# TensorE waits once for the low halves of two pieces, or of both units of a load

**Profiler page.** One profiled execution on the slowest core, in us unless ns is written; L12 is line 12 of the kernel. 1 busy time (PEld: TensorE's weight loads), 2 busy tenths in 40 slices (PEclk: granted clock), 3 DMA queues, 4 the chain that ended last, 5 costly groups with the idle time before them and its releaser, 6 DMA issues. The chain is left out here.

```text
span 1961.1 us, 23708 instructions
## 1 busy us (share of the span) xinstructions
PE 1835.9 (94%) x8301; PEld 1332.2 (68%) x8301; DVE 1407.9 (72%) x2115; ACT 1031.0 (53%) x1597; POOL 100.4 (5%) x98
## 2 busy tenths in 40 slices
PE   7998999999999999999999988897899999999994
PEld 6887777777888777777755445554788666665662
DVE  5988555455698855546657976425999998999993
ACT  5644555444564455544532112203888877778871
POOL 1000000000000000000003201000000100000001
PEclk9999999999999999999999989998999999999997
DMA  7544444345554444434555422233999999999993
GB/s 236 172 140 145 135 129 119 119 120 178 168 172 141 147 132 121 126 119 143 173 161 159 130 87 96 86 111 118 363 380 375 388 415 408 416 417 416 415 405 110
DMA packets 134229, 411.33 MB, mean 210 GB/s; under 512 B 16316, under 2 KB 18108, under 8 KB 107232
## 3 DMA queue, kind: packets, MB, share of 16 engines
q1 hardware_dynamic: 128912, 405.47, 58.8%
q0 software_dynamic: 5200, 4.36, 0.8%
HBM read 406.55 MB, written 12.66 MB: 214 GB/s over the span
## 5 line engine op out<-in xcount | busy, mean ns | idle before, releaser
L1248 DVE TENSOR_TENSOR w_lo<-w_raw,w_hi 128x1024 fp32r<-128x1024 f32 x344 | 413.3, 1217 | 246.2 <-ACT w_hi L2235 226.0
L2235 ACT CAST w_hi<-w_raw 128x1024 fp32r<-128x1024 f32 x266 | 277.5, 1047 | 165.8 <-PE bank L713 156.9
L711 PE MATMUL bank<-w_hi,h_hi 128*128 128x512 f32 x800 | 326.7, 408 | 14.4 <-DVE w_lo L1248 13.7
L713 PE MATMUL bank<-w_hi,h_lo 128*128 128x512 f32 x800 | 315.2, 394 | 0.0
L712 PE MATMUL bank<-w_lo,h_hi 128*128 128x512 f32 x800 | 314.8, 393 | 0.0
L711 PEld LDWEIGHTS bank<-w_hi,h_hi 128*128 128x128 f32 x800 | 151.8, 190 | 51.0 <-issue 14.2
L713 PEld LDWEIGHTS bank<-w_hi,h_lo 128*128 128x128 f32 x800 | 152.0, 190 | 33.7
L2406 ACT ACTIVATE r<-bank,small 128x256 f32<-128x256 f32 (+1 forms) x152 | 63.9, 425 | 205.9 <-DVE small L1251 205.9
L712 PEld LDWEIGHTS bank<-w_lo,h_hi 128*128 128x128 f32 x800 | 152.4, 191 | 28.9
L762 PE MATMUL bank<-w_raw,h_all 128*128 128x512 f32 (+1 forms) x320 | 142.4, 601 | 1.1 <-DVE h_all L1248 1.1
L1248 DVE TENSOR_TENSOR w_lo<-r,w_hi 128x1024 fp32r<-128x1024 f32 x106 | 125.1, 1217 | 0.2 <-ACT w_hi L2532 0.2
(11 more groups left out here) (421 smaller groups left out, 3464.2 us busy)
## 6 DMA issues: line engine op xcount, KB each, us to landing
w_raw<-in_w_in SPq DMA_DIRECT2D x236, 512.0 KB, 3.7
r<-in_w_gate SPq DMA_DIRECT2D x70, 1024.0 KB, 7.3
w_raw<-in_w_down SPq DMA_DIRECT2D x70, 1024.0 KB, 7.3
r<-in_w_up SPq DMA_DIRECT2D x35, 1024.0 KB, 9.4
w_raw<-in_w_up SPq DMA_DIRECT2D x35, 1024.0 KB, 9.0
w_raw<-in_w_proj SPq DMA_DIRECT2D x48, 512.0 KB, 3.7
w_raw<-in_w_out SPq DMA_DIRECT2D x24, 512.0 KB, 4.1
w_raw<-in_w_mem_kv SPq DMA_DIRECT2D x8, 512.0 KB, 4.6
```

Source lines behind the costliest of these rows:

```text
L711: e.matmul(out_, sh, mh, start=first, stop=False, skip_group_check=shared)
L713: return e.matmul(out_, sl, mh, start=False, stop=last, skip_group_check=shared)
L1248: o.did(v.tensor_tensor(out_, a, b, op), sem, value)
L2235: a.copy(halves(n)[0], raw_of(n)).then_inc(w_hi, 1)
```

**Starting point.**

| | before |
|---|---|
| median of 3 runs (lowest to highest) | 1963.55 us (1963.31 to 1967.39) |
| profiled execution: its time / its span | 1963.26 us / 1961.1 us |
| TensorE matmul busy | 1835.9 us (94%) |
| VectorE busy | 1407.9 us (72%) |
| ScalarE busy | 1031.0 us (53%) |
| 0 to 950 us (the layers): TensorE / VectorE busy | 914.2 / 631.8 us |
| 1450 to 1900 us (experts): TensorE / VectorE busy | 434.7 / 417.9 us |
| 1450 to 1900 us: DMA share in its three stretches of 150 us | 0.99, 1.01, 1.01 |

**Computes.**

```python
for layer in range(DEPTH):                        # DEPTH = 2
    h = rms_norm(x, norm_w[layer])
    proj = jnp.einsum('bsd,de->bse', h, w_in[layer])
    ...
    branch = jnp.einsum('bsiw,iwd->bsid', ys, w_proj[layer])
    g = jax.nn.sigmoid(gates.reshape(b, s, N_BRANCH, d) + gate_bias[layer])
    x = x + jnp.einsum('bsd,de->bse', jnp.sum(g * branch, axis=2), w_out[layer])
...
for e in range(N_EXPERTS):                        # 32 experts, top 2
    hid = jax.nn.silu(t @ w_gate[e]) * (t @ w_up[e])
    out = out + combine[:, e:e + 1] * (hid @ w_down[e]).astype(F32)
```

**Modification.** In the layers TensorE waits at each even piece until the low halves of that piece and of the next are made, and not at all at an odd piece. In the experts it waits at the first unit of a load until the low halves of both units are made, and not at the second. The order of the work of every engine stays as it is.

```diff
             def next_piece():
                 n = n_piece[0]
                 n_piece[0] += 1
-                e.wait_ge(w_lo, n + 1)
+                if n % 2 == 0:
+                    e.wait_ge(w_lo, min(n + 2, n_halved))
                 return (n,) + halves(n)
...
                         else:
-                            e.wait_ge(m_lo, halved_before[u] + 1)
+                            if u % 2 == 0:
+                                e.wait_ge(m_lo, halved_before[u + 2])
                             hi, lo = unit_halves(halved_before[u])
```

**Forecast.** TensorE was taken to bound the layers, transfers the experts. From 1963.55 us, a likely zero gain (at most 3.2 us) and longer stalls of 1 to 4 us, about 2 us net, gave 1965.5 us, range 1960.5 to 1973.

**After the run.** Slower: a run takes 0.68% more time than it did.

The kernel became slower: 1978.7 us median of 5 runs (1974.44 to 1982.06) against 1963.55 us before (1963.29 to 1967.39 in 5 runs), a ratio of 1.0068 with a 95% interval of 1.0054 to 1.0082. The profiled execution took 1976.89 us with a span of 1974.8 us.

A forecast was written before the change was run, and what follows sets the result against it.

The forecast's parts named there:

- the size of a stall: Layers: a stall on an even piece grows by up to 1.2 us; half of 7 stalls gives 4.2 us, about 2 us net.
- how many: Layers: TensorE already waited for low halves 7 times, 14.6 us in all; half fall on even pieces, plus a few near misses.
- a few near misses: Layers: a few places where the low half came just in time become stalls; no separate size given.
- The premise that VectorE normally stands ahead: Layers: VectorE makes a low half in 1.18 us and normally stands two or three pieces ahead, so the added need is mostly met.
- Met waits are free: Layers and experts: a wait already met costs nothing visible, at most 0.01 us, so dropping them more likely gains zero.
- The counter-case of the prediction: TensorE's sequencer: met waits cost some 20 ns each, giving back 4 to 5 us, 1959 us; faster by over 0.2% had chance 0.13.
- The experts' time: Experts: transfers are the limit; at the load read, the change costs and gains nothing.
- the waits for w_down: Experts: TensorE's 14.5 us of waits there are for w_down, not for low halves.
- low halves made 4 us ahead: Experts: both low halves of the load begun at 1710.39 us were done at 1706.21 us, 4 us early.
- the bound on the gain: Layers and experts: dropping 133 and 190 waits at 0.01 us each gains at most 3.2 us, more likely zero.

**Why the prediction was wrong.**

The prediction was 1965.5 us in a range of 1960.5 to 1973 us, with no change beyond 0.2% as the likeliest; the kernel took 1978.7 us, 0.68% more than before.

**The main cause.** In the layers an even piece that was ready now stands until the odd piece behind it is ready too, and TensorE, which sets the pace there, does nothing meanwhile. Its waits for low halves in the layers went from 13.7 us in 6 to 25.8 us in 13. With this half of the change alone the kernel took 1978.18 us (ratio 1.0059), with the experts' half alone 1964.09 us (0.9986), and with pairs everywhere in the layers but at the 19 pairs whose second low half had come late before, 1966.1 us (1.0005, with an interval of 0.9991 to 1.0019). So it is those 19 pairs. In the profiles of the change and of this last kernel TensorE spent the same time at half of its clock in the layers (20.5 us), and from the first matmul of the layers' first piece to that of their last one it took 994.3 us with all pairs and 983.6 us without those 19: 10.7 us. Five short stretches around late pairs make up 10.4 us of these.

**The step that failed: the size of a stall.** The prediction let a stall on an even piece grow by up to 1.2 us, the time VectorE takes to make one more low half, and came to 4.2 us at most and about 2 us net. The measure was the wrong one. What a merged wait takes away is the work that TensorE would have done on the even piece until the odd one's half came, up to a whole piece, 2.7 us. Where the odd piece is late, the wait for it moves ahead of its even partner: the stall for piece 47 grew from 1.95 to 4.68 us. Where the even piece is late, the odd one's half need not follow 1.2 us behind: at piece 180 VectorE did the branch's work in between and made it 4.5 us behind, and the stall grew from 1.92 to 4.67 us. Two stalls grew by less than the 1.2 us, as forecast: those at piece 0 (4.23 to 5.18 us) and at piece 48 (1.50 to 2.20 us). While TensorE stands for the odd piece's half alone, both halves of the even piece lie finished and unused.

**The step that failed with it: how many.** The prediction spoke of a few near misses beside the 7 stalls that the list of TensorE's waits had (6 of them in the layers). That list shows only waits that were not hidden. The 2.75 us stall at piece 30 came from a place without any wait: there the low half of piece 31 had been done 0.15 us before it was needed. What had to be read was, for every even piece, when the next piece's low half was made against when TensorE began the piece; 19 of 133 were late by that measure, up to 4.9 us. The premise that VectorE normally stands ahead did hold: when TensorE began a piece, the next one's low half was made at 229 of 265 pieces, and not at the 19 even and 17 odd ones.

**What the pairing costs depends on where the pairs begin.** The second layer's pieces are the first layer's shifted by 133, so its late pieces fall on the other side of a pair. With pairs that begin at odd pieces the kernel took 1975.77 us, hardly less, but the loss changed layers: from its start on piece 22 to that on piece 32 TensorE, which had taken 32.3 us before, went from 37.0 us back to 32.6 us, and for the same work in the second layer (155 to 165; 32.1 us before) from 32.4 to 35.5 us. The sum hardly moved, as 17 odd pieces had been late where 19 even ones had. A fixed price per pair or per stall would not have moved.

**A term that was missing: the clock.** After the stall of 2.75 us at piece 30 TensorE's granted clock was 0.50 (1.2 GHz) and matmuls came 0.43 us apart in place of 0.23 us, so that pieces 22 to 32 lost 4.8 us in all. The Trainium skill, page TensorE: Matmul & The Clock Gate, section on HAM oscillation, tells of this, matmuls that start cold again after each long wait for data; this trace agrees, at a stall shorter than the waits of the page's example. The clock did not fall behind every stall: with pairs that begin at odd pieces the stall of 2.62 us at piece 163 was followed by a granted clock of 1.00, and that stretch lost 3.4 us. The clock is a part and not the main cause: of the kernels with the old waits at the late pairs two also had 20.5 us at the half clock in the layers, and the layers of these took 983.5 and 983.6 us, 2.1 and 2.2 us more than in the profile before. With the 10.7 us of the late pairs that makes up the 12.9 us by which the layers grew.

**What held.** Met waits are free as far as can be measured: 114 fewer gave a ratio of 1.0005, and the lower end of its interval, 0.9991, allows 1.8 us or 16 ns each. The counter-case of the prediction put them at some 20 ns, a price that no row shows. The Trainium skill, page Perfetto Trace Analysis, section Tensor Engine Instruction, says that an instruction waits for its semaphores in a queue ahead of the engine while the sequencer goes on decoding; the trace is in keeping with it, with 0.23 us across a border of two pieces as inside one. The experts' time also came out as forecast, and the waits for w_down stayed at 14.5 us. The reading behind it, low halves made 4 us ahead, was that of one load: at the experts' first unit the wait for low halves grew from 0.9 to 2.7 us, which the time does not show. By its own lists the kernel has 35 blocks there, 420 units and 368 of them halved (not 36, 432 and 380), so the change drops 184 waits in the experts and not 190; the bound on the gain stays 3.2 us (317 times 0.01 us).

**What to carry to other kernels.**

A wait for two buffers where one would do takes away one buffer of the run-ahead, and where the second is late it can cost up to the work that the first would have given (2.7 us a place here). So look where the producer is late, and at which of the two, before merging waits on the engine that sets the pace. The view of waits does not show how near a met wait came; for that, set the time the producer finished beside the time the consumer began. Removing waits that are already met from TensorE brought nothing that could be measured here.

**What the runs showed of the hardware.**

The time at the half clock is not a fixed property of a program. With the same waits in the layers, the profile of the kernel before had 10.2 us of it there and that with only the experts' waits changed 20.5 us, with 6 waits for low halves in the layers of each, of 13.7 and 13.5 us. Nor does the same stall always bring it: TensorE stood 1.95 us for piece 47 in the first and 1.96 us in the second, and behind that stall the granted clock (third number from the end) was 1.00 in the first and 0.50 in the second:

```profile
171.00:174.50 3.50, 3.04 (x12) 2.17 (x12) 3.50 (x4) 0.34 (x1) 0.00 (x0) 1.00 0.51 150
171.40:174.80 3.40, 3.40 (x9) 2.63 (x10) 3.40 (x4) 0.00 (x0) 0.00 (x0) 0.50 0.51 154
```

So a difference of 2 us between two profiles of these layers (981.4 and 983.5 us) says nothing of the code.
